# Early loads for the second seven-product block, and another order of copies at the exit

## What was changed

For w = 1 alone the raw quarters are loaded earlier and elsewhere: b11 and b21 into `wa` once the low half of the last plain gate slab is formed (`raw_free`), b12 and b22 into slots 6 and 12 of `wa` once TensorE has used that slab (`wslot_free`). Slot 6 is written by `high_pair(1)`, so this copy now waits for the two sums that read b12. In block 0 ACT copies the second accumulator out ahead of `high_b22(1)` and of the gate's Silu. At the end of the stage hidden blocks 4 to 21 and the second down slab are split in the last period (n = FAST) instead of before it, and hidden blocks 0 to 3 on DVE behind `gate_one`.

```diff
 def taken(f, w, name):
+    if w == 0 and name in ("gated1", "second"):
+        name = "second" if name == "gated1" else "gated1"
     return position(TAKEN, f, w, name)
...
         def raw_b12(w):
-            return lnw[:, 4 if w % 2 else 3, 0:HALF]
+            return wa_f[:, 6, :] if w == 1 else lnw[:, 4 if w % 2 else 3, 0:HALF]

         def raw_b22(w):
-            return lnr[:, 0:HALF] if w else we_f[:, 10, :]
+            return we_f[:, 10, :] if w == 0 else wa_f[:, 12, :] if w == 1 else lnr[:, 0:HALF]
+
+        def raw_t4(w):
+            return lnw[:, 4, 0:HALF] if w == 1 else raw_b12(w)
...
                 load(0, raw_b12(0), 1, 0)
-                sp.wait_ge(wslot_free, up.n1 + 2)
+                sp.wait_ge(raw_free, up.n1 + 1)
+                load(1, weight_low(1, "b11", plain=True), 0, 0)
+                load(1, weight_low(1, "b21", plain=True), 0, 1)
+                sp.wait_ge(wslot_free, up.n1 + 1)
+                load(1, raw_b12(1), 1, 0)
+                load(1, raw_b22(1), 1, 1)
                 sp.wait_ge(up_free, up.g0 + PLAIN - 1 + 3)
-                for w in range(1, FAST):
-                    if w >= 2:
-                        sp.wait_ge(ev("w_prod"), products_done(layer, w - 2, "p2"))
-                        sp.wait_ge(ev("w_lo"), weight_at(layer, w - 2) + 4)
+                for w in range(2, FAST):
+                    sp.wait_ge(ev("w_prod"), products_done(layer, w - 2, "p2"))
+                    sp.wait_ge(ev("w_lo"), weight_at(layer, w - 2) + 4)
...
                 def high_pair(w):
...
+                    if w == 1:
+                        act.wait_ge(ev("w_sums"), sums_at(i_ffn, 1) + 2)
                     A(both(w, True), both(w, False, plain=True), ACT.Copy).then_inc(ev("w_hi"), 1)
...
                     if m < FAST:
                         high_pair(m)
                         high_three(m)
+                    if n == 0:
+                        second_out(0)
+                    if m < FAST:
                         high_b22(m)
                     if n == FAST - 1:
                         hidden_high(0, 4)
                     if n == FAST:
-                        hidden_high(12, 20)
+                        hidden_high(4, PLAIN)
+                        act.wait_ge(ev("w_prod"), products_done(i_ffn, FAST - 2, "p3"))
+                        split_high(down, 1, 1)
                     if n < FAST:
                         gated_one(n)
-                        second_out(n)
+                        if n:
+                            second_out(n)
                     if n == FAST - 1:
-                        hidden_high(4, PLAIN)
                         split_high(down, 0, 0)
                     if n >= 1:
                         gated_two(n - 1)
                     if m < FAST:
                         high_t4(m)
-                    if n == FAST - 1:
-                        hidden_high(PLAIN, 12)
-                        act.wait_ge(ev("w_prod"), products_done(i_ffn, FAST - 2, "p3"))
-                        split_high(down, 1, 1)
                     if n == FAST:
-                        hidden_high(20, FB)
+                        hidden_high(PLAIN, FB)
...
-                    V.tensor_tensor(raw_b12(w), b21, t2, ALU.subtract).then_inc(ev("w_sums"), 1)
+                    V.tensor_tensor(raw_t4(w), b21, t2, ALU.subtract).then_inc(ev("w_sums"), 1)
...
-                    if n == FAST - 1:
-                        hidden_low(0, 4)
-                    if n == FAST:
-                        hidden_low(12, 16)
                     if n >= 1:
                         hidden_one(n - 1)
                     if n < FAST:
...
                     if n == FAST - 1:
+                        hidden_low(0, 4)
+                    if n == FAST:
                         hidden_low(4, PLAIN)
-                    if n == FAST:
-                        hidden_low(16, 20)
                     if n >= 1:
                         gate_two(n - 1)
                         hidden_two(n - 1)
                     if m < FAST:
                         low_t4(m)
-                    if n == FAST - 1:
-                        hidden_low(PLAIN, 12)
                     if n == FAST:
-                        hidden_low(20, FB)
+                        hidden_low(PLAIN, FB)
```

More of the change, by code:

```diff
@@ L641, in ffn @@
                     load(w, raw_b12(w), 1, 0)
-                    if w >= 2:
-                        sp.wait_ge(ev("w_lo"), weight_at(layer, w - 1) + 3)
+                    sp.wait_ge(ev("w_lo"), weight_at(layer, w - 1) + 3)
                     load(w, raw_b22(w), 1, 1)
@@ L1877, in high_t4 @@
                         act.wait_ge(ev("w_prod"), products_done(i_ffn, w - 2, "p4"))
-                    A(weight_high(w, "t4"), raw_b12(w), ACT.Copy).then_inc(ev("w_hi"), 1)
+                    A(weight_high(w, "t4"), raw_t4(w), ACT.Copy).then_inc(ev("w_hi"), 1)
                 def first_out(w):
@@ L2650, in low_t4 @@
                     dve.wait_ge(ev("w_hi"), weight_at(i_ffn, w) + 4)
-                    V.tensor_tensor(weight_low(w, "t4"), raw_b12(w), weight_high(w, "t4").bitcast(F32), ALU.subtract
+                    if w == 1:
+                        dve.wait_ge(ev("w_lo"), weight_at(i_ffn, w) + 3)
+                    V.tensor_tensor(weight_low(w, "t4"), raw_t4(w), weight_high(w, "t4").bitcast(F32), ALU.subtract
                                     ).then_inc(ev("w_lo"), 1)
```

## The computation

```python
def swiglu(x, w_gu, w_down):
    gu = x @ w_gu
    return (jax.nn.silu(gu[..., :D_FF]) * gu[..., D_FF:]) @ w_down

x = layer_norm(ALPHA * x + h, ln_g[i, 0], ln_b[i, 0])
x = layer_norm(ALPHA * x + swiglu(x, w_gu[i], w_down[i]), ln_g[i, 1], ln_b[i, 1])
```

## Where the time went without the edit

| | before |
|---|---|
| median of 3 runs | 1740.55 us (1732.05 to 1746.36) |
| the profiled execution's own time | 1739.81 us |
| its span | 1738.0 us |
| mean granted TensorE clock | 0.961 |
| TensorE matmuls (PE) | 1586.6 us busy, 91% of the span |
| TensorE weight loads (PEld) | 1468.6 us, 84% |
| VectorE (DVE) | 1005.9 us, 58% |
| ScalarE (ACT) | 723.5 us, 42% |
| GpSimd (POOL) | 397.3 us, 23% |

### Profiler output for the unedited kernel

One profiled execution on the slowest core, in us unless ns is written; L12 is line 12 of the kernel. 1 busy time (PEld: TensorE's weight loads), 2 busy tenths in 40 slices (PEclk: granted clock), 3 DMA queues, 4 the chain that ended last, 5 costly groups with the idle time before them and its releaser, 6 DMA issues.

```text
span 1738.0 us, 44380 instructions
## 1 busy us (share of the span) xinstructions
PE 1586.6 (91%) x19184; PEld 1468.6 (84%) x19184; DVE 1005.9 (58%) x1429; ACT 723.5 (42%) x1259; POOL 397.3 (23%) x242
## 2 busy tenths in 40 slices
PE   6989999899999987999978888889899989999997
PEld 6976999899999986888957666666799989999996
DVE  2146688788762237533265566653478877775224
ACT  3257254355451115233354455543334445452112
POOL 3335320000023331223432232330340000003330
PEclk9999999999999997999978999999999999999999
DMA  6710233233222223312211111110423133322221
GB/s 188 200 34 18 81 115 95 79 98 93 79 84 84 83 65 83 115 50 73 63 27 34 28 29 34 34 31 18 128 73 104 48 111 93 88 79 83 84 66 54
DMA packets 286338, 131.58 MB, mean 76 GB/s; under 512 B 99323, under 2 KB 283180, under 8 KB 286004
## 3 DMA queue, kind: packets, MB, share of 16 engines
q1 hardware_dynamic: 281794, 121.67, 25.2%
q10 hardware_dynamic: 4370, 7.34, 1.2%
HBM read 116.86 MB, written 12.64 MB: 75 GB/s over the span
## 4 chain that ended last, share of the span: by engine, by line
PE 76%; issue 8%; DVE 8%; ACT 5%; POOL 2%; DMA 1%; SPq 0%; DVEq 0%; ACTq 0%; POOLq 0%
PE ps L946 40%; PE ps L1032 18%; PE ps L1340 2%; PE ps L1330 2%; POOL wl L774 1%; ACT S L2043 1%; PE ps L1453 1%; PE ps L1248 1%; PE ps L1294 1%; DVE xl_all L2470 1%; DVE mf L2889 1%; PE ps L1478 1%; PE ps L1376 1%; PE ps L1432 1%; ACT tt L2247 1%
## 5 line engine op out<-in xcount | busy, mean ns | idle before, releaser
L774 POOL TENSOR_TENSOR wl<-raw,wh 128x1024 fp32r<-128x1024 f32 (+1 forms) x92 | 263.3, 2863 | 985.2 <-ACT wh L1726 971.7
L1726 ACT CAST wh<-raw 128x1024 fp32r<-128x1024 f32 (+1 forms) x112 | 127.5, 1139 | 450.6 <-PE ps L946 440.6
L946 PE MATMUL ps<-xh_all,wh 128*128 128x288 f32 (+1 forms) x1152 | 256.6, 304 | 28.2 <-DVE xl_all L2546 14.4
L946 PE MATMUL ps<-xh_all,wl 128*128 128x288 f32 (+1 forms) x1152 | 250.9, 299 | 0.0
L946 PE MATMUL ps<-xl_all,wh 128*128 128x288 f32 (+1 forms) x1152 | 250.1, 298 | 0.0
L1032 PE MATMUL ps<-xo,wa 128*128 128x288 f32 x1432 | 218.2, 298 | 8.1 <-ACT lnw L1900 8.1
L946 PEld LDWEIGHTS ps<-xh_all,wh 128*128 128x128 f32 x1152 | 189.1, 192 | 39.9 <-issue 16.7
L1032 PEld LDWEIGHTS ps<-xo,wa 128*128 128x128 f32 x1432 | 203.3, 190 | 8.6 <-issue 8.6
L946 PEld LDWEIGHTS ps<-xl_all,wh 128*128 128x128 f32 x1152 | 188.4, 192 | 0.0
L946 PEld LDWEIGHTS ps<-xh_all,wl 128*128 128x128 f32 x1152 | 187.7, 191 | 0.0
L1032 PE MATMUL ps<-xo,we 128*128 128x288 f32 x1024 | 158.8, 300 | 15.1 <-ACT lnw L1894 15.1
(11 more groups left out here) (438 smaller groups left out, 2886.0 us busy)
## 6 DMA issues: line engine op xcount, KB each, us to landing
raw<-in_ffn_w_down SPq DMA_DIRECT2D x32, 704.0 KB, 4.2
raw<-in_ffn_w_gu SPq DMA_DIRECT2D x28, 512.0 KB, 3.7
raw<-in_rwkv_w_rkv SPq DMA_DIRECT2D x24, 512.0 KB, 3.5
we_f<-in_ffn_w_gu SPq DMA_DIRECT2D x34, 256.0 KB, 3.2
lnw<-in_ffn_w_gu SPq DMA_DIRECT2D x30, 256.0 KB, 3.9
wa_f<-in_ffn_w_gu SPq DMA_DIRECT2D x28, 256.0 KB, 3.1
lnr<-in_ffn_w_gu SPq DMA_DIRECT2D x28, 256.0 KB, 2.9
raw<-in_attn_w_qkv SPq DMA_DIRECT2D x24, 256.0 KB, 3.5
```

The costliest lines, as they stand in the source:

```text
L774: nc.gpsimd.tensor_tensor(wl[:, s, 0:ph.kb, :], raw[:, s, 0:ph.kb, :], wh[:, s, 0:ph.kb, :].bitcast(F32), ALU.subtract).then_inc(raw_free, 1)
L946: out = mm(ps[:, 2 * a + b, 0:n], w[:, s, k, :], o[:, k, b, 0:n] if wide else (hidden_of(k0 + k) if o is h_a else o[:, k0 + k, :])[:, t0:t ...
L1726: nc.scalar.copy(wh[:, s, 0:ph.kb, :], raw[:, s, 0:ph.kb, :]).then_inc(hi_done, 1)
```

## Expected

TensorE's idle time at both joints of the seven-product blocks was taken as the bound. Entry 6.0, exit 3.6 and clock about 1 make 10.6 us per layer, 21 us over two layers: 1719 us forecast, range 1709 to 1732.

## Measured

New time over old: 0.9903, so faster.

| | before | after |
|---|---|---|
| median of nine runs each | 1739.76 us (1732.05 to 1746.36) | 1723.35 us (1719.57 to 1727.98) |
| ratio, 95% interval | | 0.9903 [0.9885, 0.9922] |
| the profiled execution's own time | 1739.81 us | 1719.57 us |
| its span | 1738.0 us | 1717.7 us |
| mean granted TensorE clock | 0.961 | 0.959 |

The changed kernel is 16.4 us faster by the medians, almost 1%. Lines have moved: line 1040 after holds what line 1032 held before (the seven-product matmuls), line 954 what line 946 held.

A forecast was written before the change was run, and what follows sets the result against it.

The forecast's parts named there:

- The likeliest case: Whole kernel: faster by over 1%, chance 0.64; within 1% had 0.32, slower by over 1% 0.04.
- The entry: Start of the seven-product blocks: early loads let TensorE resume near 325.8 instead of 331.75, 6.0 us earlier per layer.
- The exit: End of the seven-product blocks: ScalarE's third accumulator copy runs once the product is done, regaining some 3.6 of 4.07 us.
- The clock: Behind the entry's pause: granted clock averaged 0.87 over 13 us, losing 1.7 us; about 1 us per layer should return.
- The copies should stay ahead.: Down product: VectorE's hidden-block copies, 0.69 us a block, should keep ahead of TensorE's 0.80 us.
- The sum: Both layers: entry 6.0, exit 3.6 and clock about 1 make 10.6 us per layer, 21 us in all.
- The strongest way to a slower kernel: Fifteen late copies cost 10.4 us per layer, VectorE's pace cancels the entry's gain: 1754 us; slower by over 1%, chance 0.04.

## Review

### Why the prediction was right

**The outcome.** 1719 us was forecast, with a range of 1709 to 1732; 1723.35 us was measured, 16.4 us faster than before where 21 us were forecast. The likeliest case was a gain above 1%; the measured ratio, 0.9903 [0.9885, 0.9922], falls just short of it, with 1% inside the interval. A second set of runs gave 0.9889 [0.9863, 0.9915].

**The main cause: the early loads.** Before, block 1's weight quarters were issued only when the last plain block had given up its buffer (320.44 us); the last of them took 4.46 us to land, and ScalarE's second accumulator copy, VectorE's low halves and TensorE stood behind it. Loaded into used-up slab memory, all four are issued by 312.10 us and are there when VectorE gets to them at 321.76. With the early loads alone the pause in front of p5 fell from 7.38 to 2.24 us, and the kernel took 1727.12 us against 1741.80, 14.7 us less. With the copy moved and the loads left late it took 1738.28 us, 0.9983 [0.9961, 1.0006] of before: TensorE ran p5 at once and then stood 4.79 us for the low halves of the late quarters.

**The entry, 6.0 us in each layer.** Right: TensorE resumed at 325.84 instead of 331.75 us, 5.9 us earlier. The steps counted from the trace of before (two sums, the two copies of block 1 and the accumulator copy behind block 0's last low half) ran in that order with nothing between them. With the entry's part alone, its copy order included, the kernel took 1728.31 us, 13.5 us less. The medians don't separate that from the loads alone; the copy order shows only in the pause, 2.24 us without it and 1.27 with it.

**The exit, 3.6 us in each layer.** Right in the pause: ScalarE's third copy now follows the product at once, and 4.07 us became 0.59, that is 3.5 us. With the reordered copies alone the kernel took 1735.40 us, 0.9978 [0.9957, 0.9999] of before: the traces show the exit's part, the run times barely do.

**The clock, about 1 us in each layer.** Undersized. The 1.7 us lost behind the entry's pause were discounted to "about 1", and the exit was left out. Behind the entry's pause the granted clock was 0.50, behind the exit's it averaged 0.67 over the last 24 matmuls; with both pauses short it is 1.00. That gave 1.6 us behind the entry and 1.4 us at the exit, 3.0 us in layer 0.

**"The copies should stay ahead."** Wrong: TensorE has to wait for one of them, and the down product took 142.1 instead of 140.8 us in layer 0, with the same stops in layer 1. The sum compared rates, 0.69 us of VectorE against 0.80 us of TensorE for a hidden block, and left out that VectorE can be held. GpSimd begins to split the second down slab (488.60, 3.24 us) just before the third of VectorE's copies, which begins at 488.67 and takes 3.79 us instead of 0.69. The gate of the last block waits behind it, the first hidden block behind the gate is late, and TensorE waits 0.62 us for it. TensorE stops a second time at 506.99, for 0.23 us, until just behind the end of GpSimd's split of the next slab (503.27 to 507.12). The ScalarE copy which that split needs came directly behind ScalarE's fifteen hidden-block copies (493.21 to 501.93), so the moved copies are the likely cause there too; the trace names no releaser for this stop, and the remaining 0.5 us of the 1.3 is not traced to a cause. GpSimd's split met a VectorE instruction before as well (3.05 us for one of 0.46), at a time when TensorE stood for ScalarE. The Trainium skill, "SBUF — State Buffer", section "Who interferes with whom", says that a VectorE instruction with two SBUF inputs contends with a GpSimd instruction that reads SBUF, and that issue order decides which of the two is held. The trace agrees: the copy, begun 0.07 us later, ended 0.6 us behind GpSimd's split (492.46 against 491.84).

**The sum.** 5.9 + 3.5 + 3.0 - 1.3 = 11.1 us in layer 0, where 10.6 was forecast: two errors of opposite sign, so that the agreement is in part luck. In two pairs of traces the two layers together gain 20.2 to 22.8 us, while the medians gain 16.4 and 16.9. The intervals of the two sets of runs are 13.6 to 20.0 us, which leaves out the 21 us of the forecast, and 14.8 to 23.8 us, which holds them. Part of such a gap is single executions: the rest of the program, which the change leaves alone, took 919.6 and 927.0 us in two traces of the same kernel, and the down product itself has two lengths (below). Its shorter length was seen in 3 of 10 products behind the old exit and in none of 6 behind the new one. If the new exit never has it, the kernel before gains some 2 us a run from it on average (3.5 us, two products a run, 3 in 10), an estimate from too few products to be more. Whether more than chance lies in the gap stays open.

**The strongest way to a slower kernel**, hidden-block copies that hold TensorE for 10.4 us in each layer, did not come: the down product is 1.3 us longer in layer 0. Its other half, an entry that gains nothing because VectorE sets the pace, failed too: VectorE came to block 1's sums 4.9 us earlier (321.7 against 326.6).

### What to carry to other kernels

Where an engine stands for a copy, follow what that copy's engine waits for: moving the copy up alone only moved the pause here, from p5 to p1 of the next block (4.79 us), while the early transfer shortened it by 5.1 us. Memory whose last reader finishes during the previous stage is a place for the next stage's first transfers, even if for one block only. When copies are moved behind a stage, look for what holds the copying engine there: a rate of 0.69 against 0.80 us did not show the 3.79 us that one copy took beside GpSimd.

### What the runs showed of the hardware

The same down product has two paces at full granted clock. In the run with the entry's part alone (the early loads and block 0's copy order, with the old exit) it took 137.29 us in layer 0 and 140.81 us in layer 1, 1056 matmuls both times: 130.0 and 133.3 ns each. Windows of that run:

```profile
505.00:545.00 40.00, 40.00 (x310) 40.00 (x310) 10.71 (x7) 7.52 (x7) 14.12 (x5) 1.00 0.31 91
1580.00:1620.00 40.00, 40.00 (x302) 40.00 (x302) 9.98 (x6) 6.64 (x6) 14.94 (x5) 1.00 0.29 85
```

310 against 302 matmuls fit into 40 us, with a clock of 1.00 and no idle time in either. Of sixteen down products in eight traces three ran at the faster pace, one of them in the kernel before. All three stood behind the old exit (ten products), none behind the new one (six). What selects the pace was not found. At 3.5 us a product it is part of why single runs of one kernel differ. The Trainium skill, "TensorE: Matmul & The Clock Gate", section "Wait — 56ns, not 53.3ns?", gives N / 2.4 GHz and about 2.5 ns more from the start of one full-clock matmul to the next, back to back; as an estimate by that page 288 columns would take 122.5 ns. The traces show 130.0 and 133.3 ns for matmuls that each load new weights, a case for which that section gives no time; the measurement decides.

How long TensorE had stood did not settle at which clock it resumed. With the early loads alone it stood 2.24 us before the same twelve matmuls in both layers. Windows of that run right behind the pauses:

```profile
332.90:334.50 1.60, 1.60 (x12) 1.60 (x13) 1.50 (x3) 0.45 (x1) 0.00 (x0) 1.00 0.04 10
1395.80:1398.80 3.00, 3.00 (x13) 3.00 (x14) 2.10 (x3) 0.43 (x1) 0.00 (x0) 0.54 0.09 27
```

In layer 0 the granted clock stayed at 1.00 and the twelve took 1.86 us, in layer 1 it fell to 0.54 and they took 3.02 us. Of two pauses of the same length one cost 1.2 us more. The exit agrees: behind the same pause of 4.07 or 4.08 us the last 24 matmuls took between 4.85 and 6.10 us in the ten old exits that were traced, at mean granted clocks of 0.50 to 0.67, against 3.4 us at 1.00 behind the short pause of the change.
